# Splitting a stage's first weight unit, and other small pieces, one stage earlier in a two-layer mixer

### What is the reference?

```python
h = rmsnorm(x, norm_mix[l])
proj = h @ w_in[l]
hg_q, hg_f, hg_i, hg_g, s5_u, rt_q, rt_k, rt_v, rt_g, gate_logits = jnp.split(proj, split_at, axis=-1)
o_hg = hgrn2(hg_q, hg_f, hg_i, hg_g, lower_bounds[l], hgrn_norm[l])
o_s5 = s5(s5_u, ...)                  # ends in y * sigmoid(y @ w_glu + b_glu)
o_rt = retention(rt_q, rt_k, rt_v, rt_g, positions)
gates = sigmoid(gate_logits + b_gate[l]).reshape(bsz, length, 3, d)
merged = (gates[:, :, 0] * (o_hg @ wb[:e0]) + gates[:, :, 1] * (o_s5 @ wb[e0:e1])
          + gates[:, :, 2] * (o_rt @ wb[e1:]))
x = x + merged @ w_out[l]
```

### Which lines change?

Five pieces, all in the mixer of both layers:

- The high and low buffers of the projection outlive the three stages. Unit 0 of the gates stage and of the second stage is split at the end of the stage before; in its own stage the low part's place is taken by an empty instruction.
- The semaphores of the gates' stores are no longer of the stage. The wait for the last stores moves from the end of the gates stage to ACT's first copy out of the second stage.
- The sines of the second stage follow unit 12 instead of 15, and DVE's steps pause at units 13 to 15.
- The clearing of `att` follows unit 1's low part, and GpSimd waits for the first low part.
- The first branch is split in the glu stage instead of at the head of the merge stage.

```diff
@@ class Linear
     def low(self, v, t, p, first, q):
-        v.wait_ge(self.s["hi_done"], t * 4 + q + 1)
+        if self.primed and (t, q) == (0, 0):
+            v.engine_nop().then_inc(self.s["lo_done"], 1)
+            return
+        v.wait_ge(self.s["hi_done"], t * 4 + q + (0 if self.primed else 1))
...
+    def prime_high(self, a, following):
+        a.wait_ge(following.arrived[0], 16)
+        a.wait_ge(self.s["unit_mm"], 4 * self.n - 1)
+        a.copy(self.hi[0][:].rearrange("p (k n) -> p k n", n=P), following.raw[0][:, :, 0:P]).then_inc(self.s["hi_done"], 1)
+
+    def prime_low(self, v, following):
+        v.wait_ge(self.s["hi_done"], 4 * self.n + (0 if self.primed else 1))
+        v.tensor_tensor(self.lo[0][:].rearrange("p (k n) -> p k n", n=P), following.raw[0][:, :, 0:P],
+                        self.hi[0][:].rearrange("p (k n) -> p k n", n=P).bitcast(F32), ALU.subtract).then_inc(self.s["lo_done"], 1)
@@ def scalar (Linear)
         over_pairs(a, self.n, tile)
+        if following is not None:
+            self.prime_high(a, following)
         self.last_blocks(a, copy)
@@ forgetting_stage
-                lin.scalar(a, copy, logs)
+                lin.scalar(a, copy, logs, following)
...
                 lin.vector(v, None, forget)
+                lin.prime_low(v, following)
@@ second_stage
-                lin.scalar(a, copy, lambda n: work.sines(a) if n == 15 else None)
+                lin.scalar(a, copy, lambda n: work.sines(a) if n == 12 else None)
...
                 steps = work.make(v)
-                lin.vector(v, None, lambda n: next(steps, None))
-                for _ in steps:
-                    pass
+                lin.vector(v, None, lambda n: next(steps, None) if n not in (13, 14, 15) else None)
@@ glu_stage
             def _(a):
+                a.copy(b_hi, branch).then_inc(s["branch_hi"], 1)
                 for b in range(4):
...
             def _(v):
+                v.wait_ge(s["branch_hi"], 1)
+                v.tensor_tensor(b_lo, branch, b_hi.bitcast(F32), ALU.subtract).then_inc(s["branch_lo"], 1)
                 for b in range(4):
@@ gates_stage
                 lin.sync(sp, following, rest_tile)
-                for p in range(2):
-                    sp.wait_ge(rested[p], 16 * (weights.n // 2))
...
+                lin.prime_high(a, following)
                 for done in range(gone, NU):
                     lin.block_out(a, done // 4, done // 4 % 2, done % 4, copy)
...
             def _(pool):
+                pool.wait_ge(s["lo_done"], 1)
...
-                st.link(v.memset(att[:], 0.0))
                 for n in range(NU):
                     t, x = divmod(n, 4)
                     lin.low(v, t, t % 2, t < 2, x)
-                    if n in level_at and n:
+                    if n == 1:
+                        st.link(v.memset(att[:], 0.0))
+                    elif n in level_at and n:
...
                 finish()
+                lin.prime_low(v, following)
@@ merge_stage
-        early = {0: 0, 6: 1, 12: 2}
+        early = {6: 1, 12: 2}
@@ mixer_layer
             def second_out(t, b, bank):
+                if (t, b) == (0, 0):
+                    for p in range(2):
+                        a.wait_ge(m.rested[p], 16 * (l + 1) * (w_gate.n // 2))
                 return a.copy(...)
```

More of the change, by code:

```diff
@@ L204, in two_tiles, with split_units, __init__ @@
     return [ctx.enter_context(buffer(nc, f"w{i}", [P, KD, W], F32, side)) for i in range(2)]
+def split_units(nc, ctx, side=None):
+    return [[ctx.enter_context(buffer(nc, f"w_{x}{i}", [P, KD * P], F32R, side)) for i in range(2)] for x in ("hi", "lo")]
 class Linear:
-    def __init__(self, nc, ctx, s, kind, weights, act, nb, N, psum, norm=None):
-        self.nc, self.s, self.n, self.weights, self.norm = nc, s, weights.n, weights, norm
+    def __init__(self, nc, ctx, s, kind, weights, act, nb, N, psum, norm=None, split=None, primed=False):
+        self.nc, self.s, self.n, self.weights, self.norm, self.primed = nc, s, weights.n, weights, norm, primed
         self.kinds = (kind,) * weights.n if isinstance(kind, str) else kind
@@ L222, in __init__ @@
         self.raw, self.ready = weights.raw, weights.arrived
-        self.hi = [ctx.enter_context(buffer(nc, f"w_hi{i}", [P, KD * P], F32R)) for i in range(2)]
-        self.lo = [ctx.enter_context(buffer(nc, f"w_lo{i}", [P, KD * P], F32R)) for i in range(2)]
+        self.hi, self.lo = split if split is not None else split_units(nc, ctx)
     def unit_of(self, t, p, q):
@@ L333, in last_blocks, with scalar @@
                 self.block_out(eng, self.n - 1, (self.n - 1) % 2, b, copy)
-    def scalar(self, a, copy=None, beside=None):
+    def scalar(self, a, copy=None, beside=None, following=None):
         def tile(t, p, first):
@@ L518, in norm_stage, with forgetting_stage @@
             block.tensor(norm.turns)
-def forgetting_stage(nc, m, io, l, gain, weights, act, psum, copy, z, k, following):
+def forgetting_stage(nc, m, io, l, gain, weights, act, psum, copy, z, k, following, split):
     with ExitStack() as ctx, stage(nc, *LINEAR_SEMS, *Norm.SEMS, "first_unit", "dve_step", "f_ready", "log_done", "summed", *BlockTables.SEMS, weights=weights) as s:
         norm = Norm(nc, ctx, m, s, m.X, TB, [gain], [act], psum)
-        lin = Linear(nc, ctx, s, ("fm", "fm", "fm", "tm"), weights, act, TB, T, psum, norm)
+        lin = Linear(nc, ctx, s, ("fm", "fm", "fm", "tm"), weights, act, TB, T, psum, norm, split)
         lb, om = (ctx.enter_context(buffer(nc, n, [P, H], F32)) for n in ("lb", "om"))
@@ L606, in linear_stage, with second_stage @@
             block.vector(lambda v: lin.vector(v, copy if on == "vector" else None))
-def second_stage(nc, m, io, l, weights, act, psum, copy, waves):
+def second_stage(nc, m, io, l, weights, act, psum, copy, waves, split):
     with ExitStack() as ctx, stage(nc, *LINEAR_SEMS, *WaveTables.SEMS, weights=weights) as s:
-        lin = Linear(nc, ctx, s, ("fm", "fm", "fm", "tm", "fm"), weights, act, TB, T, psum)
+        lin = Linear(nc, ctx, s, ("fm", "fm", "fm", "tm", "fm"), weights, act, TB, T, psum, split=split, primed=True)
         work = WaveTables(m, io, l, s, lambda n, sh: ctx.enter_context(buffer(nc, n, sh, F32)), waves)
@@ L1215, in _, with glu_stage @@
                                   psum[:, 6 + b % 2, :].rearrange("p (j n) -> p n j", j=J5)).then_inc(s["out_copied"], 1)
-def glu_stage(nc, m, w, y, out, sm, psum, weights, gates):
-    with stage(nc, "mm_done", "sig_done", "out_done") as s:
+def glu_stage(nc, m, w, y, out, sm, psum, weights, gates, branch, b_hi, b_lo):
+    with stage(nc, "mm_done", "sig_done", "out_done", "branch_hi", "branch_lo") as s:
         c0 = COL["b_glu"][0]
@@ L1247, in _, with gates_stage @@
                     v.tensor_tensor(out[:, b, :], out[:, b, :], y[:, b, :], ALU.mult).then_inc(s["out_done"], 1)
-def gates_stage(nc, m, l, weights, h, sm, q, b, g, k, vtm, out, psum, io, following):
+def gates_stage(nc, m, l, weights, h, sm, q, b, g, k, vtm, out, psum, io, following, split):
     c0, cn = COL["b_gate"][0], COL["hgrn_norm"][0]
@@ L1264, in gates_stage @@
     n2 = H * T
-    with ExitStack() as ctx, stage(nc, *LINEAR_SEMS, "rested0", "rested1", "masks_in", "dve_step", "exp_in", "exp_done",
+    with ExitStack() as ctx, stage(nc, *LINEAR_SEMS, "masks_in", "dve_step", "exp_in", "exp_done",
                                    "mix_ready", "mm_done", "level_taken", "inter_ready", "inter_mm", "inter_copied",
@@ L1269, in gates_stage @@
         held = [sb(f"gates{i}", [P, 4, T]) for i in range(2)]
-        rested = (s["rested0"], s["rested1"])
-        lin = Linear(nc, ctx, s, "fm", weights, h, 4, T, psum)
+        rested = m.rested
+        lin = Linear(nc, ctx, s, "fm", weights, h, 4, T, psum, split=split, primed=True)
         masks = sb("masks", [P, NL + 1, P], I32)
@@ L1286, in copy @@
             if t >= 2 and x == 0:
-                nc.scalar.wait_ge(rested[t % 2], 16 * (t // 2))
+                nc.scalar.wait_ge(rested[t % 2], 16 * (l * weights.n // 2 + t // 2))
             return nc.scalar.activation(held[t % 2][:, x, :], bank, ACT.Sigmoid, bias=sm[:, c0 + t * 4 + x:c0 + t * 4 + x + 1])
@@ L1542, in _ @@
                     pe.wait_ge(s["w_lo"], n + 1)
-                    if n % KD == 0:
-                        pe.wait_ge(s["branch_lo"], br + 1)
+                    if n % KD == 0 and br:
+                        pe.wait_ge(s["branch_lo"], br)
                     if n >= 8:
@@ L1600, in _ @@
                         br = early[n]
-                        v.wait_ge(s["branch_hi"], br + 1)
+                        v.wait_ge(s["branch_hi"], br)
                         v.tensor_tensor(operand(p_lo, br), branches[br], operand(p_hi, br).bitcast(F32), ALU.subtract).then_inc(s["branch_lo"], 1)
@@ L2496, in mixer_layer @@
             h = ctx.enter_context(hi_lo(nc, "hT", [P, KD, T], "right"))
+            split = split_units(nc, ctx, "right")
```

(12 more changed lines are left out.)

### Where does the old version spend its time?

One profiled execution on the slowest core, in us unless ns is written; L12 is line 12 of the kernel. 1 busy time (PEld: TensorE's weight loads), 2 busy tenths in 40 slices (PEclk: granted clock), 3 DMA queues, 4 the chain that ended last, 5 costly groups with the idle time before them and its releaser, 6 DMA issues. The chain is left out here.

```text
span 4742.4 us, 54048 instructions
## 1 busy us (share of the span) xinstructions
PE 4425.2 (93%) x21160; PEld 3606.9 (76%) x21160; DVE 2663.5 (56%) x4492; ACT 1724.4 (36%) x2184; POOL 852.2 (18%) x588
## 2 busy tenths in 40 slices
PE   5889888889999999999998997989999999999998
PEld 5678666667888888888877875667788888878886
DVE  5554354337755532788875433453776554258887
ACT  3334223333335542333333422323333454333333
POOL 0420010000000000566633101000000000046663
PEclk9999999999999999999999998899999999999999
DMA  4422114221445664899963221321234566479997
GB/s 160 164 105 100 67 55 143 89 80 68 143 147 191 201 198 166 315 352 354 355 225 122 98 90 47 117 105 43 87 138 146 169 203 210 151 285 354 355 353 272
DMA packets 360286, 832.57 MB, mean 176 GB/s; under 512 B 43616, under 2 KB 204128, under 8 KB 346208
## 3 DMA queue, kind: packets, MB, share of 16 engines
q1 hardware_dynamic: 314976, 694.72, 41.8%
q0 software_dynamic: 45056, 134.38, 7.6%
HBM read 678.42 MB, written 146.37 MB: 174 GB/s over the span
## 5 line engine op out<-in xcount | busy, mean ns | idle before, releaser
L2110 POOL DMA_INDIRECT pick_d<-gelu_of_dots,pick x256 | 279.5, 1092 | 2825.8 <-DMA gelu_of_dots<-ge 2565.4
L2252 DVE TENSOR_TENSOR ul<-u,uh 128x1024 fp32r<-128x1024 f32 x256 | 313.6, 1225 | 742.1 <-ACT uh L2189 741.3
L311 DVE TENSOR_TENSOR w_lo<-w,w_hi 128x1024 fp32r<-128x1024 f32 x168 | 253.7, 1513 | 521.3 <-ACT w_hi L306 519.8
L2131 PE MATMUL psum<-h_lo,uh 128*128 128x512 f32 x2048 | 516.8, 395 | 17.8 <-DVE ul L2252 17.8
L2131 PE MATMUL psum<-h_hi,ul 128*128 128x512 f32 x2048 | 509.4, 391 | 0.0
L2131 PE MATMUL psum<-h_hi,uh 128*128 128x512 f32 x2048 | 505.8, 389 | 0.0
L2163 PE MATMUL psum<-vh,ah 128*128 128x512 f32 x1536 | 475.4, 391 | 19.2 <-DVE al L2386 19.0
L2220 ACT CAST vh<-v 128x1024 fp32r<-128x1024 f32 x256 | 268.9, 1050 | 588.4 <-PE psum L2163 582.3
L2163 PE MATMUL psum<-vl,ah 128*128 128x512 f32 x1536 | 473.2, 389 | 0.0
L2163 PE MATMUL psum<-vh,al 128*128 128x512 f32 x1536 | 473.0, 389 | 0.0
L2131 PEld LDWEIGHTS psum<-h_lo,uh 128*128 128x128 f32 x2048 | 382.0, 189 | 96.6 <-DVE ul L2252 19.4
(11 more groups left out here) (439 smaller groups left out, 6614.8 us busy)
## 6 DMA issues: line engine op xcount, KB each, us to landing
u<-in_peer_u SPq DMA_DIRECT2D x256, 512.0 KB, 3.7
v<-in_peer_v SPq DMA_DIRECT2D x256, 512.0 KB, 6.5
gelu_of_dots<-ge SPq DMA_DIRECT2D x256, 256.0 KB, 2.2
gates_by_group<-held SPq DMA_DIRECT2D x24, 2048.0 KB, 9.8
act<-gelu_of_dots SPq DMA_DIRECT2D x256, 192.0 KB, 7.0
gate<-gates_by_group SPq DMA_DIRECT2D x64, 768.0 KB, 8.3
w<-in_w_fm SPq DMA_DIRECT2D x12, 2048.0 KB, 8.5
w<-in_w_gate SPq DMA_DIRECT2D x12, 2048.0 KB, 8.1
```

The source lines that it names most:

```text
L311: v.tensor_tensor(self.shaped(self.lo[q % 2], t), self.unit_of(t, p, q), self.shaped(self.hi[q % 2], t).bitcast(F32), ALU.subtract).then_i ...
L2110: pool.indirect_dma_start(pick_d[:, c:c + 1], None, every_dot, bass.IndirectOffsetOnAxis(ap=pick[:, 1, c:c + 1], axis=0)).then_inc(m.dots_ ...
L2131: mm = nc.tensor.matmul(dot_bank(n), w[r][:, k, :], h[:, k, :], start=(x == 0 and k == 0), stop=(x == 2 and k == KD - 1))
L2252: v.tensor_tensor(fw(ul[r]), u[r][:], fw(uh[r]).bitcast(F32), ALU.subtract).then_inc(s["u_lo"], 1)
```

### What were the times without the change?

| | |
|---|---|
| device time, median of 3 | 4745.44 us (4741.9 to 4751.99) |
| the profiled execution's own time | 4744.22 us |
| its span | 4742.4 us |
| PE busy | 4425.2 us (93%) |
| DVE busy | 2663.5 us (56%) |
| ACT busy | 1724.4 us (36%) |
| mean granted TensorE clock | 0.968 |
| last matmul of forgetting / gates / second stage ends, layer 0 | 281.4 / 480.1 / 613.3 us |
| store of the last gates issued (SP, L1292) | 480.86 us |
| sines, layer 0 (ACT L980, L981) | 571.42 to 575.1 us, after a table load from 570.13 |

### What was expected?

The prediction took PE to set the mixer's pace. Four stretches gave 21.9 us a layer, 43.8 in two, plus about 5 us a layer from slow starts: 54 us in sum, so 4691 us, range 4678 to 4703.

### Did it help?

Faster: a run takes 1.0% less time than it did.

The changed kernel takes 4694.82 us (median of three, 4694.17 to 4707.15) against 4745.44 us: 50.6 us less, ratio 0.9899 with an interval of 0.9869 to 0.993. The profiled execution is the slowest of the three (4707.15 us, span 4705.3), so the two traces differ by 37.1 us only.

The account below looks back on a forecast made before the run.

Parts of the forecast that it names:

- Gates stage: Start of the mixer's gates stage: with unit 0 split ahead, PE starts at about 284.5 instead of 289.11, 4.6 us off.
- Second stage: Start of the second stage: without the store wait and PE's later start, 6.2 us earlier, less 1.2: 5.0 us.
- its small loss: Second stage: phases' load queues behind the store, DVE's first table step precedes unit 1's low part; 1.2 us taken back.
- Sines: Second stage: after unit 12 the sines' 5.1 us fit under a unit of 5.6 us; PE's 8.7 us idle goes.
- Merge: Merge stage: without branch splitting (1.90 and 2.29 us) before the weights' split, PE starts near 756.8, 3.6 us off.
- Slow starts: After the waits PE begins slowly, costing 1.6 to 2.6 us; about 5 us a layer recovered, at the sines and partly elsewhere.
- The strongest rival, a late weight tile: Both stages: late tile holds ACT, stores delay second stage; 15 us at four boundaries, 4757 us; slower by over 0.2%: 0.02.

### Why was the prediction right in its total, and where its steps failed?

The main cause of the 50.6 us: PE lost idle time and slow starts at four places a layer (31.2 us at three of them in the two layers, and 7 at the merge), and, unforeseen, each of its products in the projection became 7 ns faster (16 us); of what this gave, the S5 stage (the state-space branch, which the change doesn't touch) took back 33 us at a lower clock in the traces. In the two traces, which differ by 37.1 us, the gates and second stages fell by 56.9 us, the stages from the glu to the residual by 10.0 us and the forgetting stage by 2.6 us, while S5 grew by 32.8 us. That the forecast of 54 us came so near the medians is in part luck: of two effects that it did not have, the faster products gave about 16 us and S5 took about 33. In the traces they leave the gain 17 us short of the forecast; the median execution lay 12 us below the traced one, and no trace shows where.

- **Gates stage, 4.6 us forecast a layer: right.** PE's idle time before its first product fell from 7.70 to 2.88 us, by 4.8 us, and alike in layer 1 (7.70 to 2.87).
- **Second stage, 5.0 us forecast a layer: right, and its small loss too.** Idle time fell by 5.9 us (8.08 to 2.22; 7.84 to 1.98 in layer 1), and the phases' load, which lands behind the last store, put 1.61 us before unit 1 (0.99 in layer 1; 1.2 were forecast). With the wait for the stores put back, the gates and second stages took 9.0 us more in the two layers, as forecast, but the whole kernel took 4690.8 us, no more than with the change; in the two traces S5 took 31 us less. The scatter of the few executions (4679 to 4697 and 4694 to 4707 us) is too wide to say what the wait costs the kernel.
- **Sines, 8.7 us forecast a layer: mis-sized.** The step was that 5.1 us of table load and sines fit under a unit of 5.6 us. They end at 540.1 us, but the next unit's cast and subtraction (about 1.0 and 1.2 us) come after them, and PE waited 2.52 us in either layer. The term is 6.2 us.
- **Merge, 3.6 us forecast a layer: right.** 6.96 became 3.47 us.
- **Slow starts, 5 us forecast a layer: right in the sum, not in either layer.** The forecast took the first eight products at 3.78 us against 2.03 us later on (the second number stands in the trace, but not in the rows that the forecast names). After the waits were gone they took 2.11 us in layer 0, and the granted clock of the gates and second stages rose there from 0.95 and 0.95 to 1.00 and 1.00. In layer 1 it rose from 0.95 and 0.93 to 0.97 and 0.99 only: the gates stage still began at half clock (3.67 us), and so did the unit behind the sines (1.22 us for two products). What is left of the 56.9 us after idle time (15.3 and 15.9 in the two layers) and pace (7.9 a layer) is 9.9 us: 8.0 in layer 0, 2.0 in layer 1. A term that the forecast put at nothing failed: it let the clock change only where a wait went, and left the stages behind as they were.
- **The strongest rival, a late weight tile, didn't come.** PE's first product started 0.1 us after the stage in both stages. Its sum is off besides: 4691 and four times 15 us make 4751, not 4757.
- **Not in the forecast: pace.** Products started every 234 ns before and every 227 ns after. The change moved the buffers of the weights' parts from a multiple of 64 bytes to 32 bytes off one, where the activations lie. Moved alone, they gave the same pace (5.44 us for a unit of 24 products, 5.62 before). A pad of 32 bytes in the changed kernel undid it (5.60 us) and cost 16.9 us in the gates and second stages, the kernel then taking 4724.62 us. The Trainium skill, "TensorE: Matmul & The Clock Gate", section "Back-to-back issue gap", gives N / 2.4 + 2.5 ns as the gap of an isolated product, by which an estimate for 512 columns is 215.8 ns, and about 131 ns as what a stream of weight loads and products sustains. The measured 227 and 234 ns, of such a stream in fp32r, lie above both, and the measurement decides.
- **Not in the forecast: the S5 stage's clock.** The same instructions took 60.1 and 70.9 us before, 87.5 and 76.3 us after: 58.0 us of the stage were at half clock in layer 0 and 34.1 in layer 1, against 0 and 23.9 before. It does not take the whole change: moving the buffers alone made the kernel slower (4753.99 against 4741.82 us) though the waits stayed, and so did the sines alone (4756.41 us) though PE idled less. What the runs speak for is that a few us in the start of the retention stage ahead of S5 decide. With five useless copies (2.66 us) before retention the changed kernel took 4676.82 us and S5 60 us in both layers, with two copies (1.1 us) 4709.34 us and 76 us. Each kernel was traced once, though, and the longer idle time of the five copies may have a part in it. The Trainium skill, same page, section "HAM oscillation — how this bites in real kernels", tells of a clock that falls again and again with waits; every halved stretch here was at 0.50 of full speed (1.2 GHz of 2.4), as the page has it, but the long one is no case of its waits: PE was busy for 5.71 of the 6.8 us before it and for 34.1 of its 34.1 us, on small products.

Against the trace the sum closes: 54 us forecast, 16 more of pace, 5 less at the sines and 33 less of clock given back in S5 make 32, and the forgetting stage's 2.6 us 35, where the traces differ by 37.1. The median came out at 4694.82 us against 4691. That the unprofiled executions were 12 us faster than the profiled one goes with their mean granted clock, 0.970 and 0.972 against 0.968.

Open: why the long halved stretch follows one place of the start and not the other. In all sixteen S5 stages at hand (two a trace) the stage took 60 to 73 us when the first halved stretch of retention began 14.3 to 15.0 us after retention did, and 76 to 89 us when it began at 12.8 to 13.6 or at 15.6 us; no run here shows the rule behind it. That 32 bytes of a start address make 7 ns is shown for this projection's layout only: in the cross attention of both traces, both operands at multiples of 64 bytes, products started every 232 ns, and in the mixer's residual product, both at multiples of 64 too, every 227 ns, so the rule behind it isn't known either.

### What carries over to other kernels?

A kernel whose PE clock is halved now and then is best judged stage by stage, with the granted clock beside each length: here two parts that shortened their own stages (by 14.6 and 14.8 us in the two layers) made the whole slower by 15 and 12 us, and the changed kernel with 2.7 us of useless work a layer was 32.5 us faster than with 1.1 us. Change a schedule and look at the untouched stages behind it before the change is called good or bad. When buffers move, compare the spacing of the products as well: here 32 bytes of an address were worth 16.9 us, more than the waits at the sines (12.4 us).

### What did the runs show of the hardware that was not expected?

- Products of 128x512 in fp32r started every 227 ns with weights and activations both 32 bytes off a multiple of 64, and every 234 ns with the weights at a multiple of 64, the rest equal. The Trainium skill, "SBUF — State Buffer", section "Operand start alignment", asks for no more than a multiple of the element's size, which both places are, and says that it is about legality and not speed; on speed the run with the pad shows the 7 ns.
- The granted clock was at half for 34.1 us on end while PE was busy all of that time, in ten of sixteen S5 stages, and at full speed through the same part of the stage in the other six (in four of them S5 took 60 us; in two, where it fell later, 71 and 73). The stage's length followed it: 60 us at 1.00, 76 us at 0.78, 87 to 89 us at 0.65 to 0.67.
